# Six attention heads scored as (queries times key weights) times x, two by formed keys

## The diff under test

Keys are formed for heads 0 and 1 only. For heads 2 to 7 the queries are multiplied with the key weights (`key_queries`, a half named KW holds eight unsplit blocks of 128x128), the product is split by ScalarE and VectorE (`take_queries`), and multiplied with the split x of the window (`key_scores`), token by query, in four banks. The result is scaled by rstd (`take_scores`) and transposed into the bank of the scores, where the softmax is as before. The order of the stream changes: two key tiles, one forget tile, 24 halves of own columns, the 12 halves of KW, then the other forget tiles with the last 24 own halves. The evictions and decays of the forget tiles get places of their own (DECAY_AT), and the larger part of the bias, the masks, the convolution's weights and p are loaded at the KW halves.

```diff
+KEY_TILES = 2
+QH = HEADS - KEY_TILES
...
-for (_kind, _h), _follow in zip([(_kind, _h) for _kind in "KF" for _h in range(HEADS)][2:],
-                                [(0, 4), (4, 3)] + [(3, 2), (2, 3), (2, 2)] * 2 + [(3, 2), (4, 0)] + [(0, 0)] * 4):
+OF += [("F", 0, _k) for _k in range(2)]
+OF += [_own.pop(0) for _ in range(24)]
+
+OF += [("KW", 0, _k) for _k in range(QH * KT // 8)]
+for _i, _follow in zip(range(1, HEADS), [(2, 3), (5, 6), (8, 0)] + [(0, 0)] * 4):
     for _k in range(2):
-        OF.append((_kind, _h, _k))
+        OF.append(("F", _i, _k))
         OF += [_own.pop(0) for _ in range(_follow[_k])]
...
-WHOLE = {_half for _half in OF if _half[0] in ("AV", "IV")}
+WHOLE = {_half for _half in OF if _half[0] in ("AV", "IV", "KW")}
...
-KEYS_AT = []
 for _h in range(HEADS):
-    SC_AT.append(max([LAST["K", _h] + 2, AQ_T[_h // GH] + 1] + [x + 2 for x in SC_AT[-1:]]))
-    KEYS_AT.append(max([LAST["K", _h] + 1, NORM_AT + 4] + [x + 1 for x in SC_AT[_h - 2:_h - 1] if _h >= 2]))
+    SC_AT.append(AQ_T[0] + 1 if _h == 0 else LAST["KW", 0] + 1 if _h == KEY_TILES else step_after(SC_AT[-1], 2.8))
     PT_AT.append(max([step_after(SC_AT[-1], 3.5)] + [x + 1 for x in PT_AT[-1:]]))
+KEYS_AT = NORM_AT + 4
+DECAY_AT = [SC_AT[HEADS - 1] + 2]
+for _h in range(1, HEADS):
+    DECAY_AT.append(max(LAST["F", _h] + 1, DECAY_AT[-1] + 2))
...
-                    sp.dma_start(mask[:], masks).then_inc(const_in, 16)
-                    sp.dma_start(p_own[:], pT).then_inc(const_in, 16)
-                    sp.dma_start(bias[0:T], bias_rows).then_inc(const_in, 16)
-                    sp.dma_start(conv_c[:], conv).then_inc(const_in, 16)
+                    sp.dma_start(bias[0:T, 0:KEY_TILES], bias_rows[:, 0:KEY_TILES]).then_inc(bias_in, 16)
+                if u == FIRST["KW", 0] // 2:
+                    sp.dma_start(bias[0:T, KEY_TILES:], bias_rows[:, KEY_TILES:]).then_inc(late_in, 16)
+                    sp.dma_start(mask[:], masks).then_inc(late_in, 16)
+                    sp.dma_start(p_own[:], pT).then_inc(late_in, 16)
+                    sp.dma_start(conv_c[:], conv).then_inc(late_in, 16)
...
+            def take_queries(m):
+
+                act.wait_ge(*formed(m))
+                if m >= 3:
+                    act.wait_ge(ks_added, m - 2)
+                nc.scalar.activation(kq_hi[m % 3][:], bank[4 + m % 2][:, 0:QH * T], ACT.Copy).then_inc(kq_high, 1)
+
+            def take_scores(j):
+                act.wait_ge(ks_done, j + 1)
+                nc.scalar.activation(key_score[:, j, :], bank[j][:, 0:QH * T], ACT.Copy,
+                                     scale=tok_rstd[:, j:j + 1]).then_inc(ks_act, 1)
+
...
+            def take_queries(m):
+                dve.wait_ge(kq_high, m + 1)
+                nc.vector.tensor_tensor(kq_lo[m % 3][:], bank[4 + m % 2][:, 0:QH * T], kq_hi[m % 3][:].bitcast(F32),
+                                        ALU.subtract).then_inc(kq_low, 1)
+
+            def take_scores(j):
+                dve.wait_ge(ks_done, j + 1)
+                nc.vector.tensor_scalar(key_score[:, j, :], bank[j][:, 0:QH * T], tok_rstd[:, j:j + 1], None,
+                                        ALU.mult).then_inc(ks_dve, 1)
 
...
-                for hd in range(HEADS):
-                    if n == KEYS_AT[hd]:
-                        if hd == 0:
-                            dve.wait_ge(rstd_ready, 1)
-                        keys(hd)
-                    if n == LAST["F", hd] + 1:
-                        evac_tile(HEADS + hd, f_pre)
+                if n == KEYS_AT:
+                    dve.wait_ge(rstd_ready, 1)
+                    evac_tile("K", 0, k_sb[0])
+                    evac_tile("K", 1, k_sb[1])
+                    evac_tile("F", 0, f_pre)
+                if n == LAST["KW", 0] + 1:
+                    take_scores(2)
+                    take_scores(3)
+                for hd in range(1, HEADS):
+                    if n == DECAY_AT[hd]:
+                        evac_tile("F", hd, f_pre)
...
-                    if n == LAST["F", hd] + 1:
+                    if n == DECAY_AT[hd]:
                         decays(hd)
...
+            def key_queries(n, k):
+
+                for b in range(8 * k, 8 * k + 8):
+                    m, i = divmod(b, QH)
+                    if b == 0:
+                        pe.wait_ge(own_ready, 2)
+                        pe.wait_ge(sc_read, KEY_TILES)
+                    if m == 1 and i == 0:
+                        pe.wait_ge(pt_low, KEY_TILES)
+                    if m >= 2 and i == 0:
+                        pe.wait_ge(kq_low, m - 1)
+                    mm = nc.tensor.matmul(bank[4 + m % 2][:, i * T:(i + 1) * T], raw(n)[:, b % 8 * P:(b % 8 + 1) * P],
+                                          aq[:, KEY_TILES + i, :], start=True, stop=True)
+                    if b == 8 * k + 7:
+                        mm.then_inc(half_done, 1)
+                    elif i == QH - 1:
+                        mm.then_inc(kq_formed, 1)
+                    if i == QH - 1 and m:
+                        key_scores(m - 1)
+                if n == LAST["KW", 0]:
+                    key_scores(KT - 1)
+
+            def key_scores(m):
+
+                pe.wait_ge(kq_low, m + 1)
+                if m == 0:
+                    pe.wait_ge(tile_read, KEY_TILES + 1)
+                    pe.wait_ge(own_copied, 3)
+                for j in range(ST):
+                    out = bank[j][:, 0:QH * T]
+                    x_hi, x_lo = (a[:, m, j * P:(j + 1) * P] for a in (a_hi, a_lo))
+                    nc.tensor.matmul(out, x_hi, kq_hi[m % 3][:], start=m == 0, stop=False)
+                    nc.tensor.matmul(out, x_hi, kq_lo[m % 3][:], start=False, stop=False)
+                    mm = nc.tensor.matmul(out, x_lo, kq_hi[m % 3][:], start=False, stop=m == KT - 1)
+                    if m == KT - 1:
+                        mm.then_inc(ks_done, 1)
+                if m < KT - 1:
+                    mm.then_inc(ks_added, 1)
...
             def scores(hd):
-                pe.wait_ge(tile_read, hd + 1)
-                pe.wait_ge(own_ready, hd // GH + 1)
                 if hd:
                     pe.wait_ge(sc_read, hd)
-                nc.tensor.matmul(bank[4][0:T, :], aq[:, hd, :], k_sb[hd % 2][:], start=True, stop=True).then_inc(sc_done, 1)
+                if hd < KEY_TILES:
+                    pe.wait_ge(tile_read, KEY_TILES)
+                    pe.wait_ge(own_ready, 1)
+                    mm = nc.tensor.matmul(bank[4][0:T, :], aq[:, hd, :], k_sb[hd][:], start=True, stop=True)
+                else:
+                    at = (hd - KEY_TILES) * T
+                    pe.wait_ge(ks_act, 2)
+                    pe.wait_ge(ks_dve, 2)
+                    for j in range(ST):
+                        mm = nc.tensor.transpose(bank[4][0:T, j * P:(j + 1) * P], key_score[:, j, at:at + T], ident[:])
+                mm.then_inc(sc_done, 1)
...
+    def key_blocks():
+
+        keys = w_in[0][:, PARTS["K"] * WIDTH + KEY_TILES * P:(PARTS["K"] + 1) * WIDTH].reshape(KT, P, QH, P)
+        return keys.transpose(0, 2, 3, 1).reshape(-1, 8, P, P).transpose(0, 2, 1, 3).reshape(-1, P, HW)
```

More of the change, by code:

```diff
@@ L122, in step_after @@
         n += 1
-        left -= 5.2 if OF[n][0] in "KFV" else 1.4
+        left -= 5.2 if OF[n][0] in "KF" else 4.2 if OF[n][0] == "KW" else 1.4
     return n
@@ L149 @@
         H_TURN[LAST[_kind, _c] + (2 if _c == DC - 1 else (3, 7)[_r])] = (_r, _c)
-assert KEYS_AT == sorted(KEYS_AT) and KEYS_AT[-1] <= LAST["F", 0]
+assert PT_AT[KEY_TILES - 1] < FIRST["KW", 0]
+assert DECAY_AT[3] == LAST["F", 3] + 1 and DECAY_AT[1] <= LAST["F", 2]
 assert LEVEL_AT[0][-1] < LEVEL_AT[1][0] and HIST_AT[1] + 3 <= FIRST["XR", 0]
@@ L294, in build @@
         intra = [put(f"intra{g}", [P, GH, P]) for g in range(2)]
+        scores_end, cursor[0] = cursor[0], score_at + 2 * 4 * S
+        key_score = put("key_score", [P, ST, QH * T])
+        assert cursor[0] <= scores_end
+        cursor[0] = scores_end
         head_at = cursor[0]
@@ L300, in build @@
         head_end = cursor[0]
+        cursor[0] = y_at
+        f_pre = put("f_pre", [P, S])
+        assert cursor[0] <= y_at + 4 * HEADS * T
         cursor[0] = head_at
-        f_pre = put("f_pre", [P, S])
         f_sig = put("f_sig", [P, S])
@@ L338, in build @@
         mixers_at = cursor[0]
-        cursor[0] -= 4 * GH * HIST
+        cursor[0] = xs_at
         aq = put("aq", [P, HEADS, T])
+        kq_hi, kq_lo = ([put(f"kq_{part}{i}", [P, QH * T], F32R) for i in range(3)] for part in ("hi", "lo"))
+        assert cursor[0] <= mixers_at
         cursor[0] = mixers_at
@@ L408, in build @@
         const_in = sem("const_in")
+        bias_in = sem("bias_in")
+        late_in = sem("late_in")
         eye_in = sem("eye_in")
@@ L432, in build @@
         lb_exp = sem("lb_exp")
+        kq_formed = sem("kq_formed")
+        kq_high = sem("kq_high")
+        kq_low = sem("kq_low")
+        ks_added = sem("ks_added")
+        ks_done = sem("ks_done")
```

(52 more changed lines are left out.)

## The computation

```
a = rmsnorm(h)                                   # (512, 2048)
hq, hf, hi, hg, aq, ak, av = split(a @ w_in)     # seven parts of 8 heads x 128
y_hg  = hgrn2_mixer(hq, hf, hi, hg, lb, norm_g)  # f = lb + (1 - lb) * sigmoid(hf), decays are products of f
# chunk_attention, per head, for the 64 positions of a core and the 512 up to them:
s  = (aq * 128 ** -0.5) @ ak.T + bias
y_att = softmax(s) @ av
h = h + concat(y_hg, y_att) @ w_out
h = h + (silu(conv(gate)) * conv(val)) @ w_down  # gate, val = rmsnorm(h) @ w_up
h = h + sigmoid(rmsnorm(h) @ w_ple_gate) * (p @ w_ple_proj)
out = rmsnorm(h)
```

## Baseline

| | before |
|---|---|
| time of the kernel, median of 3 runs | 934.62 us |
| span of the profiled execution, slowest core | 935.2 us (cores 930.8 to 935.2) |
| TensorE busy | 881.7 us (94%), 4514 instructions |
| VectorE busy | 675.4 us (72%), 796 instructions |
| ScalarE busy | 574.8 us (61%), 758 instructions |
| main DMA queue | 247.34 MB, 79.1% of 16 engines |
| chain that ended last | PE 71%, DMA 12%, DVE 9%, ACT 4% |

### Its profile

The page is one execution under the profiler, slowest core; times in us unless marked ns, Lnnn a source line. Parts: engine busy times, 40 slices in busy tenths (PEclk is TensorE's granted clock), DMA queues, the critical chain, the costliest instruction groups (busy, mean ns, idle before and its releaser), DMA issues.

```text
span 935.2 us, 11775 instructions; the slowest of 8 cores (930.8 to 935.2 us)
## 1 busy us (share of the span) xinstructions
PE 881.7 (94%) x4514; PEld 622.9 (67%) x4514; DVE 675.4 (72%) x796; ACT 574.8 (61%) x758; POOL 109.9 (12%) x76
## 2 busy tenths in 40 slices
PE   7999999999999999999899999999999988987785
PEld 5775677777889999999555556555555544443442
DVE  4777666666664432312898899999999989988886
ACT  4764445646321112312677988888888878876775
POOL 0000000000000000000000223423344460000011
PEclk9999999999999999999999999999999999999998
DMA  9995555465228339756999999999999999999992
GB/s 266 316 280 202 179 179 203 162 220 202 80 79 270 136 135 293 270 184 192 325 327 340 340 339 334 340 337 337 339 340 335 337 337 334 339 342 336 339 334 86
DMA packets 36818, 249.46 MB, mean 267 GB/s; under 512 B 4630, under 2 KB 5014, under 8 KB 7574
## 3 DMA queue, kind: packets, MB, share of 16 engines
q1 hardware_dynamic: 36237, 247.34, 79.1%
q10 hardware_dynamic: 525, 1.36, 0.5%
HBM read 248.16 MB, written 0.52 MB: 266 GB/s over the span
## 4 chain that ended last, share of the span: by engine, by line
PE 71%; DMA 12%; DVE 9%; ACT 4%; issue 1%; POOL 1%; SPq 1%; ACTq 0%; POOLq 0%; DVEq 0%
PE bank L1422 11%; PE bank L1424 11%; PE bank L1423 10%; DMA ring<-in_weights 7%; PE bank L1411 6%; DVE ring_lo L945 6%; PE bank L1344 5%; PE bank L1346 5%; PE bank L1345 5%; DMA spare<-in_weights 3%; PE bank L1386 3%; PE bank L1387 3%; PE bank L1389 3%; ACT w_hi L645 2%; DMA xs<-in_x 2%
## 5 line engine op out<-in xcount | busy, mean ns | idle before, releaser
L945 DVE TENSOR_TENSOR ring_lo<-ring,w_hi 128x1024 fp32r<-128x1024 f32 x368 | 449.4, 1263 | 80.0 <-ACT w_hi L645 78.8
L645 ACT ACTIVATE w_hi<-ring 128x1024 fp32r<-128x1024 f32 x368 | 376.4, 1056 | 153.1 <-PE bank L1346 91.7
L1422 PE MATMUL bank<-w_hi,n_hi 128*66 128x512 f32 x352 | 139.5, 396 | 2.5 <-DVE n_lo L1179 2.1
L1423 PE MATMUL bank<-w_hi,n_lo 128*66 128x512 f32 x352 | 138.4, 393 | 0.0
L612 POOL TENSOR_TENSOR tap<-tap,tap 128x256 f32<-128x256 f32 x22 | 51.1, 2321 | 599.0 <-DVE tap L1189 597.8
L1424 PE MATMUL bank<-ring_lo,n_hi 128*66 128x512 f32 x296 | 116.4, 393 | 0.0
L1437 PE MATMUL bank<-w_hi,f_both 128*128 128x512 f32 x172 | 77.8, 452 | 18.4 <-DVE ring_lo L945 16.1
L1344 PE MATMUL bank<-a_hi,w_hi 128*128 128x512 f32 x224 | 89.6, 400 | 0.0
L1346 PE MATMUL bank<-a_hi,ring_lo 128*128 128x512 f32 x224 | 87.4, 390 | 0.0
L1345 PE MATMUL bank<-a_lo,w_hi 128*128 128x512 f32 x224 | 87.2, 389 | 0.0
L702 ACT ACTIVATE mixed<-bank,gain 128x264 f32<-128x264 f32 x32 | 15.4, 482 | 111.8 <-PE bank L1389 111.8
(11 more groups left out here) (223 smaller groups left out, 1402.0 us busy)
## 6 DMA issues: line engine op xcount, KB each, us to landing
ring<-in_weights SPq DMA_DIRECT2D x192, 1024.0 KB, 20.3
spare<-in_weights SPq DMA_DIRECT2D x27, 1024.0 KB, 20.0
ring<-in_x_rows SPq DMA_DIRECT2D x7, 1024.0 KB, 6.1
xs<-in_x SPq DMA_DIRECT2D x8, 512.0 KB, 13.4
bias<-in_bias SPq DMA_DIRECT2D x1, 1056.0 KB
ring<-in_weights SPq DMA_DIRECT2D x4, 256.0 KB, 8.2
ring<-in_weights SPq DMA_DIRECT2D x2, 512.0 KB, 12.9
spare<-in_x_rows SPq DMA_DIRECT2D x1, 1024.0 KB, 6.8
```

The costliest lines, as they stand in the source:

```text
L645: nc.scalar.activation(high_part(n), raw(n), ACT.Copy).then_inc(hi_ready, 1)
L945: nc.vector.tensor_tensor(low_part(n), raw(n), high_part(n).bitcast(F32), ALU.subtract).then_inc(lo_ready, 1)
L1422: nc.tensor.matmul(out, x_hi[:, kt, t0:t1], hi, start=kt == 0, stop=False)
L1423: nc.tensor.matmul(out, x_lo[:, kt, t0:t1], hi, start=False, stop=False)
```

## A guess before measuring

TensorE was taken to bound the opening up to about 440 us, the weight stream the rest. TensorE gains 61.3 + 3.8 - 54 = 11 us, VectorE's bunching gives back 6: net 5 us less, about 929.5 us, range 917 to 942.

## On the chip

The edit cost 1.3% of the run time.

The changed kernel is slower. The ratio of its time to that of the kernel before is 1.0133 (95% interval 1.0116 to 1.015): 945.47 and 947.09 us against 933.76 us (median of four runs), some 12.4 us more. The forecast was 929.5 us, range 917 to 942. In some runs part of the cores had a lower granted clock throughout; such runs are left out, and for the last two experiments, where that touched nearly every run, the slowest core of the undisturbed dies is compared instead.

A forecast was written before the change was run, and what follows sets the result against it.

The forecast's parts named there:

- the opening is bound by TensorE: Up to about 440 us: TensorE busy all 20.00 us of a stretch, DMA engines 0.57 and VectorE 12.16 us.
- a shift of it reaches the end: Behind 440 us the weight stream limits, its backlog starting where the opening ends; a shift should arrive almost whole.
- The price of the six removed key tiles: Key tiles in the opening: 288 matmuls at 213 ns go, 61.3 us less for TensorE.
- The price of the key stage: Added TensorE work: 96 unsplit products, 22.3 us, and 192 products over 396 columns, 31.7 us; together 54 us.
- The scores: Six score products go, 6.2 us, and 24 short transposes come, 2.4 us: TensorE gains 3.8 us.
- TensorE's saving: In the opening: 61.3 us of key tiles plus 3.8 of scores minus 54 of added products, about 11 us.
- the term of 6 us for what VectorE gives back: Behind the key stage and in the first run of 24 own halves, bunched VectorE work costs 6 us.
- the strongest way to the other side: The bunching costs its full 20 us or so, nothing is hidden, and the kernel takes about 944 us.
- three halves of lookahead and the tiles: Behind the key stage, where VectorE wants about 60 us in some 45, these were to hide part.

The follow-up runs named there:

- the last two experiments: Changed kernel with the softmax of heads 2 to 7 over 64 of 512 columns: 1.0046, one value; then also with halved own-column splits and copies first: 0.993.

## Looking back

### Why the prediction was wrong

The main cause of the 12.4 us: the change moved the softmaxes of six heads and the first decays into one stretch behind the key stage (the twelve KW halves, in which the queries meet the key weights and the product meets x), and 24 own-column halves into one run ahead of it, and there TensorE waits for VectorE and ScalarE. (Own-column halves are the weights of AQ, OG and RQ; a split is VectorE's making of the low part of a half.) Its waits between the first own column and the start of the mixing, the XA halves, rose from 3.8 to 20.4 us, and its clock fell behind them. That this and not the new arithmetic is the cause is shown by three runs. With half of VectorE's split of each own-column half left out the changed kernel came from 1.0133 to 1.0021 of the old time, the old kernel with the same edit only to 0.9975. With nothing left out, but the short copies of a head's transposed weights put ahead of the next softmax and the next decays, it came to 1.0069. With the splits lightened, the softmaxes shortened and the copies first it came to 0.993.

Point by point.

- That the opening is bound by TensorE, and that a shift of it reaches the end: right. The values ended 13.8 us later in the profiled executions, and the time rose by 12.4 us.
- The price of the six removed key tiles: 61.3 us were forecast at 213 ns a matmul. The timelines have 227 ns between starts, so 288 matmuls are 65.4 us. The 213 ns came from dividing a window by its recorded instructions, among whose 94 there were eight short transposes and a few that only overlapped its edge.
- The price of the key stage: 54 us forecast, 56.4 us measured, in sixteen rounds of 3.51 us. The products of weights and queries are two instructions each, as assumed (192 for 96); by their starts twelve of them take 1.25 us, so 20.0 us in all against 22.3. The 192 products over 396 columns start 180 ns apart and not 165; with the step from one kind to the other they take 36.2 us against 31.7. The stage ran without a wait.
- The scores: six products of 0.86 us (5.2 us) against six sets of four transposes of 0.35 to 0.45 us (2.1 to 2.7 us), some 3 us gained where 3.8 were forecast. TensorE's saving by these rows is 65.4 - 56.4 + 3.1 = 12.1 us, or half a microsecond less; 11 us were forecast. With splits and softmaxes lightened and the copies first, TensorE's time without waits was about 9 us shorter than in the old order with lighter splits, and about 11 us with the slow matmuls of both taken off. So this step came out near, in part by luck: the tiles were priced 4.1 us too low, the products over 396 columns 4.5 us too low, and the unsplit products 2.3 us too high.
- The step that failed is the term of 6 us for what VectorE gives back, the time that TensorE would lose because VectorE's work is bunched. It measured 244.1 - 230.5 + 12.1 = 25.7 us: 16.6 us of additional waits and 9.1 us beside them. The prediction had named the bunching at its full 20 us as the strongest way to the other side and priced it at 944 us, and then took three halves of lookahead and the tiles to hide most of it.
- Why so little was hidden: the sum compared amounts of work over 45 us, and the lookahead covers the splits only. For the splits TensorE waited just 2.1 us; it waited 13.1 us for the copies of the softmax's weights and 4.4 us for own columns that ScalarE brings out, and these have no lookahead. There the order counts. A 0.42 us copy that frees a PSUM bank stood behind a 3.2 us softmax, so TensorE, which runs its program in order, stood 4.66 us before a transpose; the same copy for another head stood behind a set of decays, for 4.17 us. In turn VectorE then idled 2.85 us, since ScalarE's splits waited for buffers of the delayed TensorE, and it was busy only 14.12 of 20 us between 160 and 180 us. Putting the copy first took some 6 us off, and those two waits became 1.53 and 1.09 us. The amount of work was a limit in the first run of own columns, where VectorE was busy 17.23 of 20 us between 60 and 80 us, and halved splits took the run from 45.4 to 40.2 us.
- The clock was not in the sum at all. Behind most of the waits of 3 to 5 us the matmuls start 427 ns apart instead of 227 ns, the lower of the two levels (1.2 and 2.4 GHz), and between 160 and 220 us the granted clock is 0.83. With unused matmuls put into four of the waits it was 1.00 there on the same core, and 5.7 us (median of the cores) came back on the other instructions; the time of that kernel, 1.0097, is too near to 1.0133 to show it by itself. In the changed kernel 38 matmuls (median of the cores) have the long interval, 7.3 us in all, against 0.6 us before, so the clock is some 6.7 of the 9.1 us beside the waits; the rest was not separated. The Trainium skill says in "TensorE: Matmul & The Clock Gate", section "Part 1: The HAM clock gate (the "warmup" mystery)", that "the default state is throttled, and activity releases the throttle". By that rule a wait can cost more than its length; the trace agrees, with 427 ns behind the wait that ended at 174.02 us and 227 ns from 178.28 us on.

What stays open: how the loss behind the key stage divides between softmaxes, splits and decays. With short softmaxes alone 10.1 of 14.5 us of waits stayed, the longest of them, 5.19 us on one core, behind the decays, and the time of that kernel could not be settled. Open too is why the spans differ by less (10.1 us on the slowest cores) than the ends of the value stage (13.8 us); between 480 and 900 us the weight stream ran at 340 GB/s instead of 338 to 339, and no run tested why.

### What to carry to other kernels

When work of the bottleneck engine is taken out of a stretch, the work of the engines that feed it stays and stands closer together: sum each feeding engine per stretch against the time the bottleneck engine has left there, and ask of each hand-over by itself whether anything runs ahead for it. Here the lookahead of the splits left 2.1 us of waits, and the copies, which had none, 13.1 us. Follow the in-order programs once by hand at such a place, and put the short operation that frees a buffer ahead of the long one that nobody waits for yet. Add to TensorE's longer waits the slow matmuls behind them: here 16.6 us of additional waits came with 9.1 us beside them, some 6.7 us of it slow matmuls.

### What the runs showed of the hardware

Matmuls over 512 columns with a new weight each started 227 ns apart at the full clock and 427 ns apart behind a wait of 4.66 us. At the same place of the program, behind waits of 1.53 us (copies first) and 2.19 us (short softmaxes), they started some 230 ns apart. A wait of 3.5 us in the first run of own columns was followed by a granted clock of 0.88 to 1.00 between 80 and 100 us, by core. Matmuls that nobody needs, put into time in which TensorE waits anyway, kept the granted clock at 1.00 between 160 and 220 us on two of eight cores and at 0.91 to 0.97 on the others, where it was 0.83 to 0.91 without them, and 5.7 us (median of the cores) came back on the needed instructions.
